# Head of a feed-forward and convolution backbone: all eight sums of the first unit ahead of the column sums, and its row turned ahead of the spread of the root

## The chip, the cores and the metric

The program runs on the eight cores of one Trainium2 chip. Each core has a TensorE (matmuls), a VectorE, a ScalarE, a GpSimd and a SyncE that issues transfers; each engine works through its own queue in order and meets the others by semaphores. The cores do not wait for one another in this program. The metric is the device time in microseconds of one execution, which the slowest core sets.

## The reference, cut to what matters

Two layers of a macaron block over 512 tokens of 1024 channels. What the head of the kernel computes is the input of the first feed-forward: the tokens' root-mean-square norm, scaled and shifted by vectors that come from a conditioning vector c through a linear map.

```python
m = jnp.split((silu_c @ w_mod[i] + b_mod[i])[:, None, :], N_MOD, axis=-1)
h = h + 0.5 * m[2] * swiglu(modulate(rms_norm(h), m[0], m[1]), w_ff_in[i, 0], w_ff_out[i, 0])

def rms_norm(x):    # x * rsqrt(mean(x*x) + EPS)
def modulate(h, shift, scale):    # h * (1 + scale) + shift
```

After it come a Fourier mixer or a convolution module by layer, and a second feed-forward each.

## The kernel before

Every core first computes the whole first feed-forward of layer 0 for all 512 tokens (stage A, up to about 380 us), and from there on only its own tokens. Channels lie on the 128 partitions, in `KD = 8` chunks `k`; tokens run along the free dimension. Each fp32 product is made of three matmuls of halves: `a_hi` and `a_lo` are the high and the low part of the modulated chunk, `w_hi` and `w_lo` those of the weights. The order of each engine's work is written out by hand, engine by engine.

The head, up to about 37 us, prepares chunk after chunk of `a_hi` and `a_lo`. Two strands meet in it.

*The root.* The squares of x are summed over the chunks into `sq_sum`. TensorE sums them over the partitions (the column sums, four matmuls by a column of ones into bank 6, semaphore `s_tok`), ScalarE takes the root (`tok_std`), VectorE inverts it and writes it on four diagonals (`diag`, which lie in `tmp_b`), and TensorE spreads these over all partitions by a matmul with ones (semaphore `s_rstd_b`). VectorE then multiplies all eight chunks by the spread root (`normed`).

*The modulation of chunks 0 and 1.* The unit `first_unit`, loaded in two halves of four chunks each (`s_unit_in`), holds the columns of `w_mod` for shift and scale of the first two chunks. `first_unit_sums(ks)` multiplies chunk after chunk by silu(c) and sums them in bank 7. ScalarE copies one row of the sum (`first_row`, which lies in `tmp_b` too), TensorE turns it into columns by four matmuls with a single one, and VectorE adds the bias (`first_unit_columns`, semaphore `s_mod`). The other six chunks get shift and scale from dots on VectorE (`head_dot`).

`keep_warm(n)` issues `n` matmuls of ones whose result nobody reads. On ScalarE, `silu_b` (silu(c) spread over the partitions, for the dots) and `first_hi` (the high parts of the first weights) stand in the same queue as the root and the copy of the row. On VectorE, the queue after the root is `normed(0,1)`, `first_lo` twice, `normed(2,3)`, `first_unit_columns`, `normed(4..7)`, and then the dots with a_lo chunk by chunk.

TensorE's main work starts with chunk 0: eight matmuls with `a_hi`, then four with `a_lo`, which wait for `s_a`.

Of the kernel before, what the change touches and what calls it, by code (L numbers as in the profile page):

```python
# [27 lines left out]
ACT = mybir.ActivationFunctionType  # L28

P = 128  # L30
# [89 lines left out]
def hybrid_backbone(nc, x_pairs, c, head_pairs, ring_pairs, w_mod_first, first_halves, first_units, units, dft_tables, columns, out):  # L120
    T = x_pairs.shape[3]
    KD = 2 * x_pairs.shape[0]
# [14 lines left out]
    DIRECT = 2  # L137
# [67 lines left out]
    for u in range(RAW_SLOTS, len(NAMES)):  # L205
        _, has_unit, left = leaving.pop(0)
        while has_unit and SLOT[left] in EARLY and u >= INDEX[("conv_in", 0, 0)]:
            _, has_unit, left = leaving.pop(0)
        SLOT.append(SLOT[left] if has_unit else left)
        LOADS.append(LOADS[left] + 1 if has_unit else 1)  # L210
        BEFORE.append(left if has_unit else None)
# [18 lines left out]
    with ctx:  # L230
        def sem(name):
            return ctx.enter_context(nc.semaphore(name))
# [7 lines left out]
        ones = sb("ones", [P, P])  # L240
# [99 lines left out]
        first_row = tmp_b[0:1, 1]  # L340
# [4 lines left out]
        ps = [ctx.enter_context(nc.psum_tensor(f"bank{b}", [P, 512], F32)) for b in range(8)]  # L345
        MEAN_BANK = 6
        SPREAD_BANKS = [4, 5]
        FIRST_UNIT_BANK = 7
# [83 lines left out]
        s_first_row = sem("first_unit_row_summed")  # L432
        s_row_copy = sem("first_unit_row_copied")
        s_first_unit = sem("first_unit_summed")
# [301 lines left out]
        def _(act):  # L736
# [8 lines left out]
            def first_hi(part, ch):  # L745
                rows = slice(8 * part, 8 * part + 8)
                if part:
                    act.wait_ge(s_raw[ch], 16)
                else:
                    act.wait_ge(s_first_in[ch], 16)  # L750
                raw = raw_a[ch][:].rearrange("p (a n) -> p a n", n=P)
                act.activation(w_hi[ch][:, rows], raw[:, rows], ACT.Copy).then_inc(s_w_hi if part else s_first_hi, 1)
# [12 lines left out]
            def modulated(k):  # L765

                act.wait_ge(s_mod, max(k, 1))
                act.activation(a_hi[:, k], normed_in_a[:, k], ACT.Identity, bias=mod[:, 0, k:k + 1],
                               scale=mod[:, 0, KD + k:KD + k + 1]).then_inc(s_a_hi, 1)
                if k >= 2:  # L770
                    act.wait_ge(s_a, k - 1)
                act.activation(tmp_c[:, k % 2], normed_in_a[:, k], ACT.Identity, bias=mod[:, 0, k:k + 1],
                               scale=mod[:, 0, KD + k:KD + k + 1]).then_inc(s_a_full, 1)
# [45 lines left out]
            for k in ACT_SQUARES:  # L819
# [4 lines left out]
            act.wait_ge(s_tok, 1)  # L824
            act.activation(tok_std[:], ps[MEAN_BANK][:, 0:TC], ACT.Sqrt, bias=eps_col[:],
                           scale=1.0 / D).then_inc(s_std, 1)
            for n in range(2):
                act.wait_ge(s_spread, n + 1)
                act.activation(silu_b[:, n * MU:(n + 1) * MU], ps[SPREAD_BANKS[n]][:], ACT.Copy).then_inc(s_silu_b, 1)
            first_hi(0, 0)  # L830
            first_hi(0, 1)
            act.wait_ge(s_first_row, 1)
            act.activation(first_row, ps[FIRST_UNIT_BANK][0:1, :], ACT.Copy).then_inc(s_row_copy, 1)
            modulated(0)
            modulated(1)
            modulated(2)
# [801 lines left out]
        def _(pe):  # L1638
# [15 lines left out]
            for n in range(2):  # L1654
                pe.matmul(ps[SPREAD_BANKS[n]][:], ones[0:1, :], silu_row[:, n * MU:(n + 1) * MU], start=True, stop=True,
                          skip_group_check=True).then_inc(s_spread, 1)
            def first_unit_sums(ks):
                for k in ks:
                    if k % 4 == 0:
                        pe.wait_ge(s_unit_in[k // 4], 16)  # L1660
                    ins = pe.matmul(ps[FIRST_UNIT_BANK][:], silu_c[:, k:k + 1].to_broadcast([P, P]), first_unit[:, k],
                                    start=k == 0, stop=k == KD - 1, skip_group_check=True)
                return ins

            def keep_warm(n):

                for _ in range(n):
                    pe.matmul(ps[0][:, 0:GATE], ones[:], ones[:, 0:1].to_broadcast([P, GATE]), start=True, stop=True,
                              skip_group_check=True)

            keep_warm(12)
            pe.wait_ge(s_silu_c, 1)
            first_unit_sums(range(2))
            pe.wait_ge(s_sq_sum, KD - 1)
            for t in range(TC):
                ins = pe.matmul(ps[MEAN_BANK][:, t:t + 1], sq_sum[:, t * P:(t + 1) * P], ones[:, 0:1], start=True,
                                stop=True, skip_group_check=True)
            ins.then_inc(s_tok, 1)
            first_unit_sums(range(2, 3))
            for t in range(TC):  # L1680
                pe.wait_ge(s_diag, t + 1)
                ins = pe.matmul(ps[MEAN_BANK][:, t * P:(t + 1) * P], ones[:], diag[:, t], start=True, stop=True,
                                skip_group_check=True)
            ins.then_inc(s_rstd_b, 1)
            first_unit_sums(range(3, KD)).then_inc(s_first_row, 1)
            pe.wait_ge(s_row_copy, 1)
            for j in range(2 * DIRECT):
                ins = pe.matmul(ps[FIRST_UNIT_BANK][:, j:j + 1], first_row[:, j * P:(j + 1) * P], ones[0:1, 0:1],
                                start=True, stop=True, skip_group_check=True)
            ins.then_inc(s_first_unit, 1)  # L1690
            keep_warm(5)


# [3 lines left out]
            def first_steps(i, ch, k, start, last):  # L1697

                b = 2 * i + ch
                for s in range(2):  # L1700
                    ins = product(ps[2 * b + s][:], up_tile(w_hi, b, s, k), up_tile(w_lo, b, s, k), a_hi[:, k],
                                  a_lo[:, k], start, last)
                return ins

            pe.wait_ge(s_first, 2)
            for k in range(4):
                pe.wait_ge(s_a_hi, k + 1)
                for b in range(2):
                    for s in range(2):
                        bank = ps[2 * b + s][:]  # L1710
                        pe.matmul(bank, up_tile(w_hi, b, s, k), a_hi[:, k], start=k == 0, stop=False,
                                  skip_group_check=True)
                        pe.matmul(bank, up_tile(w_lo, b, s, k), a_hi[:, k], start=False, stop=False,
                                  skip_group_check=True)
                pe.wait_ge(s_a, k + 1)
                for b in range(2):
                    for s in range(2):
                        pe.matmul(ps[2 * b + s][:], up_tile(w_hi, b, s, k), a_lo[:, k], start=False, stop=False,
                                  skip_group_check=True)
# [7 lines left out]
            for ks in (range(4, KD - 2), range(KD - 2, KD)):  # L1727
                for i in range(2):
                    for ch in range(2):
                        pe.wait_ge(*w_ready(2 * i + ch))  # L1730
                        for k in ks:
                            pe.wait_ge(s_a, k + 1)
                            ins = first_steps(i, ch, k, False, k == KD - 1)
# [166 lines left out]
            for k in range(KD):  # L1900
                ins = pe.transpose(ps[PROJ_BANKS[k // 4]][0:WIN, k % 4 * P:(k % 4 + 1) * P], h[:, k, 0:WIN], ident[:])
# [261 lines left out]
            for half in range(2):  # L2163
                pe.wait_ge(s_ln, half + 1)
                for k in range(4):
                    kk = 4 * half + k
                    ins = pe.transpose(ps[TURN_BANKS[half]][:, k * OWN:(k + 1) * OWN],
                                       scratch_n[0:OWN, kk * P:(kk + 1) * P], ident[0:OWN, 0:OWN])
# [152 lines left out]
```

## Time and profile before

| | us |
|---|---|
| median of 2 runs (795.55 to 795.6) | 795.57 |
| the profiled execution | 795.5 |
| its span, core 6 (the slowest) | 793.6 |
| spans of the eight cores | 788.9 to 793.6 |
| TensorE busy on core 6 | 772.1 (97%) |
| VectorE busy | 680.2 (86%) |
| ScalarE busy | 400.9 (51%) |

The span runs from a core's first to its last instruction; the time of the execution is a little longer than the longest span. All moments below are counted from the start of the core's span. TensorE is busy nearly throughout, so stretches in which it waits are rare, and the largest of them lie in the first 34 us.

### The profile page before, as it was taken

To read this page: it belongs to the slowest core of one execution; us is meant where nothing else is said; L and a number is where in the kernel's file an instruction comes from. 1 tells how busy PE (TensorE), PEld (TensorE's weight loads), DVE (VectorE), ACT (ScalarE), POOL (GpSimd) and SP (SyncE) were. 2 spreads that over 40 slices of the span, in tenths; PEclk is the share of its full clock that TensorE was granted. 3 is DMA by queue.
4 is the path that set the end of the run, shared out by engine and by line. 5 is a ranking of instruction groups with operands and counts; after the bars stand their busy time and mean duration, and the time that the engine had idled before them with its cause. 6 is when DMAs were issued, how large, how long until landed. Compare 5 with 4: busy or idle time off the path is not lost.

```text
span 793.6 us, 9307 instructions; the slowest of 8 cores (788.9 to 793.6 us)
## 1 busy us (share of the span) xinstructions
PE 772.1 (97%) x3690; PEld 602.5 (76%) x3690; DVE 680.2 (86%) x790; ACT 400.9 (51%) x437; POOL 18.5 (2%) x25
## 2 busy tenths in 40 slices
PE   7899999999999999999999999999999999899996
PEld 4588888888888888887897676766667668668784
DVE  3895989879879878988999888889988799989995
ACT  3644213312212321223478677777777763369983
POOL 0000000000000000000430000000000000100000
PEclk9999999999999999999999999999999999999999
DMA  8999999989998997979629999999999983379992
GB/s 265 343 346 345 322 345 341 345 276 307 344 309 291 338 347 241 329 264 325 228 75 306 297 340 344 344 346 313 344 345 344 343 269 141 107 238 330 345 348 76
DMA packets 33036, 234.94 MB, mean 296 GB/s; under 512 B 3681, under 2 KB 3809, under 8 KB 4962
## 3 DMA queue, kind: packets, MB, share of 16 engines
q1 hardware_dynamic: 32848, 234.11, 87.6%
q8 instruction: 29, 0.48, 0.3%
q10 hardware_dynamic: 146, 0.25, 0.1%
q14 instruction: 13, 0.11, 0.0%
HBM read 234.09 MB, written 0.26 MB: 295 GB/s over the span
## 4 chain that ended last, share of the span: by engine, by line
PE 84%; DVE 7%; DMA 6%; ACT 1%; issue 0%; POOL 0%; SPq 0%; DVEq 0%
PE bank L1641 14%; PE bank L1642 14%; PE bank L1643 14%; PE bank L1993 6%; PE bank L1997 6%; PE bank L1994 6%; PE bank L1647 4%; PE bank L1649 4%; PE bank L1648 3%; DMA raw_unit<-units 3%; PE bank L2030 2%; PE bank L2031 2%; DMA mod_first_in_w<-mod_first 2%; PE bank L1925 2%; DMA ring_blocks<-ring_pairs 2%; DVE ring_blocks L1137 1%
## 5 line engine op out<-in xcount | busy, mean ns | idle before, releaser
L1166 DVE TENSOR_TENSOR set_lo<-raw_unit,set_hi 128x2048 fp32r<-128x2048 f32 x87 | 195.2, 2284 | 0.2
L810 ACT ACTIVATE set_hi<-raw_unit 128x2048 fp32r<-128x2048 f32 x87 | 165.1, 1912 | 27.3 <-PE bank L1649 14.1
L1137 DVE SCALAR_TENSOR_TENSOR ring_blocks<-ring_blocks,silu_b 128x1024 f32<-128x1024 f32 x136 | 161.2, 1218 | 2.2 <-DMA ring_blocks<-ring_pairs 2.1
L1641 PE MATMUL bank<-a_hi,w_hi 128*128 128x512 f32 x336 | 130.7, 389 | 0.0
L1642 PE MATMUL bank<-a_hi,w_lo 128*128 128x512 f32 x336 | 130.7, 389 | 0.0
L1643 PE MATMUL bank<-a_lo,w_hi 128*128 128x512 f32 x336 | 130.7, 389 | 0.0
L783 ACT ACTIVATE tmp_a<-bank 128x512 f32<-128x512 f32 x22 | 13.1, 597 | 144.9 <-PE bank L1643 144.9
L1993 PE MATMUL bank<-set_hi,x_split 128*96 128x512 f32 x208 | 82.5, 396 | 1.9 <-ACT x_split L1012 1.9
L1994 PE MATMUL bank<-set_lo,x_split 128*96 128x512 f32 x208 | 81.7, 393 | 0.0
L1133 DVE TENSOR_TENSOR w_lo<-raw_a,w_hi 128x2048 fp32r<-128x2048 f32 x31 | 70.9, 2286 | 5.5 <-ACT w_hi L762 5.5
L1643 PEld LDWEIGHTS bank<-a_lo,w_hi 128*128 128x128 f32 x336 | 63.1, 188 | 13.2
L1641 PEld LDWEIGHTS bank<-a_hi,w_hi 128*128 128x128 f32 x336 | 63.1, 188 | 13.0
L1642 PEld LDWEIGHTS bank<-a_hi,w_lo 128*128 128x128 f32 x336 | 63.1, 188 | 13.0
L1641 PE MATMUL bank<-p_hi,w_hi 128*128 128x512 f32 (+1 forms) x192 | 71.5, 372 | 0.4 <-DVE h L1267 0.4
L1642 PE MATMUL bank<-p_hi,w_lo 128*128 128x512 f32 (+1 forms) x192 | 71.3, 371 | 0.0
L1643 PE MATMUL bank<-p_lo,w_hi 128*128 128x512 f32 (+1 forms) x192 | 71.3, 371 | 0.0
L790 ACT ACTIVATE p_hi<-tmp_b 128x512 fp32r<-128x512 f32 x22 | 13.9, 632 | 91.4 <-PE bank L1643 71.2
L762 ACT ACTIVATE w_hi<-raw_a 128x2048 fp32r<-128x2048 f32 x31 | 58.6, 1905 | 0.0
L1997 PE MATMUL bank<-set_hi,x_split 128*96 128x512 f32 x208 | 56.6, 394 | 0.0
L1267 DVE SCALAR_TENSOR_TENSOR h<-bank,half_gate,h 128x512 f32<-128x512 f32 x48 | 35.5, 748 | 20.1 <-PE bank L1643 19.9
L1993 PEld LDWEIGHTS bank<-set_hi,x_split 128*96 128x96 f32 x208 | 33.5, 161 | 16.5 <-issue 2.4
L1997 PEld LDWEIGHTS bank<-set_hi,x_split 128*96 128x96 f32 x208 | 33.5, 161 | 14.3
(230 smaller groups left out, 1234.2 us busy)
## 6 DMA issues: line engine op xcount, KB each, us to landing
raw_unit<-units SPq DMA_DIRECT2D x90, 1024.0 KB, 12.2
ring_blocks<-ring_pairs SPq DMA_DIRECT2D x64, 1024.0 KB, 10.7
raw_a<-first_units SPq DMA_DIRECT2D x31, 1024.0 KB, 10.9
raw_unit_late<-units SPq DMA_DIRECT2D x10, 1024.0 KB, 12.6
gate_rows<-units SPq DMA_DIRECT2D x8, 1024.0 KB, 12.7
conv_memory<-units SPq DMA_DIRECT2D x7, 1024.0 KB, 13.1
ring_blocks<-head_pairs SPq DMA_DIRECT2D x4, 1024.0 KB, 25.0
h<-x_pairs SPq DMA_DIRECT2D x4, 512.0 KB, 8.8
```

The lines of the kernel that those rows point to most:

```text
L762: act.activation(w_hi[n % W_BUFS][:].rearrange("p a n -> p (a n)"), raw_a[n % RAW_A][:], ACT.Copy).then_inc(w_hi_ready(n)[0], 1)
L810: act.activation(set_of(v)[0][:], whole_of(v)[:], ACT.Copy).then_inc(s_unit_hi, 1)
L1133: dve.tensor_tensor(lo, raw_a[n % RAW_A][:], hi.bitcast(F32), ALU.subtract).then_inc(w_ready(n)[0], 1)
L1137: dve.scalar_tensor_tensor(out=blk, in0=blk, scalar=1.0, in1=silu_b[:], op0=ALU.mult, op1=ALU.mult, accum_out=mod_dot[:, column:column + 1 ...
L1166: dve.tensor_tensor(lo[:], whole_of(v)[:], hi[:].bitcast(F32), ALU.subtract).then_inc(s_unit, 1)
L1267: dve.scalar_tensor_tensor(out=h[:, d], in0=ps[4 + d % 4][:], scalar=half_gate[:, 0, d:d + 1], in1=h[:, d], op0=ALU.mult, op1=ALU.add).the ...
L1641: pe.matmul(bank, wh, xh, start=start, stop=False, skip_group_check=True)
L1642: pe.matmul(bank, wl, xh, start=False, stop=False, skip_group_check=True)
L1643: return pe.matmul(bank, wh, xl, start=False, stop=stop, skip_group_check=True)
L1993: pe.matmul(bank[0:WIN, :], x_hi[:, kk], wh[:, at], start=kk == 0, stop=False, skip_group_check=True)
L1994: pe.matmul(bank[0:WIN, :], x_hi[:, kk], wl[:, at], start=False, stop=False, skip_group_check=True)
L1997: ins = pe.matmul(bank[0:WIN, :], x_lo[:, kk], wh[:, at], start=False, stop=kk == KD - 1, skip_group_check=True)
```

## The change

On TensorE, the eight matmuls of the first unit's sums are issued in one go ahead of the column sums, where before two stood ahead of the column sums, one ahead of the spread of the root and five behind it. The four matmuls that turn the row stand ahead of the spread, where before they stood behind the sums. Of the twelve warm-up matmuls ahead of the sums eight are left. On ScalarE, the copy of the row comes right after the root; before, it came behind the two copies of the spread silu and the two first weight copies. The queues of VectorE, GpSimd and SyncE are the same.

```diff
@@ scalar
             act.activation(tok_std[:], ps[MEAN_BANK][:, 0:TC], ACT.Sqrt, bias=eps_col[:],
                            scale=1.0 / D).then_inc(s_std, 1)
+            act.wait_ge(s_first_row, 1)
+            act.activation(first_row, ps[FIRST_UNIT_BANK][0:1, :], ACT.Copy).then_inc(s_row_copy, 1)
             for n in range(2):
...
             first_hi(0, 0)
             first_hi(0, 1)
-            act.wait_ge(s_first_row, 1)
-            act.activation(first_row, ps[FIRST_UNIT_BANK][0:1, :], ACT.Copy).then_inc(s_row_copy, 1)
             modulated(0)
@@ tensor
-            keep_warm(12)
+            keep_warm(8)
             pe.wait_ge(s_silu_c, 1)
-            first_unit_sums(range(2))
+            first_unit_sums(range(KD)).then_inc(s_first_row, 1)
             pe.wait_ge(s_sq_sum, KD - 1)
...
             ins.then_inc(s_tok, 1)
-            first_unit_sums(range(2, 3))
+            pe.wait_ge(s_row_copy, 1)
+            for j in range(2 * DIRECT):
+                ins = pe.matmul(ps[FIRST_UNIT_BANK][:, j:j + 1], first_row[:, j * P:(j + 1) * P], ones[0:1, 0:1],
+                                start=True, stop=True, skip_group_check=True)
+            ins.then_inc(s_first_unit, 1)
             for t in range(TC):
                 pe.wait_ge(s_diag, t + 1)
...
             ins.then_inc(s_rstd_b, 1)
-            first_unit_sums(range(3, KD)).then_inc(s_first_row, 1)
-            pe.wait_ge(s_row_copy, 1)
-            for j in range(2 * DIRECT):
-                ins = pe.matmul(ps[FIRST_UNIT_BANK][:, j:j + 1], first_row[:, j * P:(j + 1) * P], ones[0:1, 0:1],
-                                start=True, stop=True, skip_group_check=True)
-            ins.then_inc(s_first_unit, 1)
             keep_warm(5)
```

TensorE's queue from the warm-up to the warm-up behind the spread, before. A line is an instruction, the semaphores that it waits for stand in brackets; the sums are the lines on `mod_first_in_w`, the column sums those on `sq_sum`, the spread those of 128x128, the turn the others on `tmp_b`.

```order
L1668 MATMUL bank<-ones 128x256 x12
L1661 MATMUL bank<-mod_first_in_w,silu_c 128x512 [waits first_unit_half_loaded0,silu_c_ready]
L1661 MATMUL bank<-mod_first_in_w,silu_c 128x512
L1676 MATMUL bank<-ones,sq_sum 128x1 [waits x_squares_added]
L1676 MATMUL bank<-ones,sq_sum 128x1 x3
L1661 MATMUL bank<-mod_first_in_w,silu_c 128x512
L1682 MATMUL bank<-tmp_b,ones 128x128 [waits rstd_diag_ready] x4
L1661 MATMUL bank<-mod_first_in_w,silu_c 128x512
L1661 MATMUL bank<-mod_first_in_w,silu_c 128x512 [waits first_unit_half_loaded1]
L1661 MATMUL bank<-mod_first_in_w,silu_c 128x512 x3
L1688 MATMUL bank<-ones,tmp_b 128x1 [waits first_unit_row_copied]
```

Of the sums two stand ahead of the column sums, one ahead of the spread and five behind it. The same place after the change:

```order
L1668 MATMUL bank<-ones 128x256 x8
L1661 MATMUL bank<-mod_first_in_w,silu_c 128x512 [waits first_unit_half_loaded0,silu_c_ready]
L1661 MATMUL bank<-mod_first_in_w,silu_c 128x512 x3
L1661 MATMUL bank<-mod_first_in_w,silu_c 128x512 [waits first_unit_half_loaded1]
L1661 MATMUL bank<-mod_first_in_w,silu_c 128x512 x3
L1676 MATMUL bank<-ones,sq_sum 128x1 [waits x_squares_added]
L1676 MATMUL bank<-ones,sq_sum 128x1 x3
L1681 MATMUL bank<-ones,tmp_b 128x1 [waits first_unit_row_copied]
L1681 MATMUL bank<-ones,tmp_b 128x1 x3
L1686 MATMUL bank<-tmp_b,ones 128x128 [waits rstd_diag_ready] x4
```

All eight sums, and with them the wait for the second half of the unit, now stand ahead of the column sums, and the wait for the copied row ahead of the spread.

ScalarE's queue behind the table load for the root, before.

```order
L825 ACTIVATE tok_std<-bank,eps_col 128x4 [waits token_sums]
L829 ACTIVATE silu_b<-bank 128x512 [waits silu_spread_in_banks] x2
L752 ACTIVATE w_hi<-raw_a 128x1024 [waits first_set_early_rows_loaded0]
L752 ACTIVATE w_hi<-raw_a 128x1024 [waits first_set_early_rows_loaded1]
L833 ACTIVATE tmp_b<-bank 1x512 [waits first_unit_row_summed]
```

The copy of the row stands last. The same place after the change:

```order
L825 ACTIVATE tok_std<-bank,eps_col 128x4 [waits token_sums]
L828 ACTIVATE tmp_b<-bank 1x512 [waits first_unit_row_summed]
L831 ACTIVATE silu_b<-bank 128x512 [waits silu_spread_in_banks] x2
L752 ACTIVATE w_hi<-raw_a 128x1024 [waits first_set_early_rows_loaded0]
L752 ACTIVATE w_hi<-raw_a 128x1024 [waits first_set_early_rows_loaded1]
```

The copy of the row has moved up by four instructions.

## Rows read from the trace of the kernel before

**Rows 1.** The cores: span, and mean granted clock of TensorE.

```profile
core 2: 793.5 us, clock 0.996
...
core 6: 793.6 us, clock 1.000
```

**Rows 2.** Chain of waits, core 6, head: start, length, what.

```profile
3.11 13.54 DMA mod_first_in_w<-mod_first
...
36.50 1.20 PE bank L1718 x4
```

**Rows 3.** Busy times, core 6: length, PE, PEld, DVE, ACT, POOL, PEclk, DMA.

```profile
38.00:380.00 342.00, 341.61 (x1507) 282.57 (x1506) 291.95 (x409) 93.23 (x90) 0.00 (x0) 1.00 0.95 319
```

**Rows 4.** TensorE in order of time, core 6: start, length, line, idle before.

```profile
16.78 1.95 PE L1661 MATMUL bank<-mod_first_in_w,silu_c 128*128 128x512 f32 x4 [0.70 <-DMA mod_first_in_w<-mod_first]
18.57 0.95 PE L1676 MATMUL bank<-ones,sq_sum 128*128 128x1 f32 x8
...
20.41 1.16 PE L1682 MATMUL bank<-tmp_b,ones 128*128 128x128 f32 x8
21.40 4.46 PE L1661 MATMUL bank<-mod_first_in_w,silu_c 128*128 128x512 f32 x10
26.54 1.05 PE L1688 MATMUL bank<-ones,tmp_b 1*128 1x1 f32 x8 [0.68 <-ACT tmp_b L833]
27.52 2.44 PE L1668 MATMUL bank<-ones 128*128 128x256 f32 x10
29.61 0.58 PE L1711 MATMUL bank<-a_hi,w_hi 128*128 128x512 f32 x1
...
33.41 1.20 PE L1718 MATMUL bank<-a_lo,w_hi 128*128 128x512 f32 x4 [1.60 <-DVE a_lo L1187]
```

**Rows 5.** The unit's tile, core 6: issues with their starts, time to landing.

```profile
L649 SPq DMA_DIRECT2D mod_first_in_w<-mod_first x2: 448/512/576, 3.1 to 3.6; - x2
...
DMA to landing us min/median/max: 13.5/14.6/15.6
```

**Rows 6.** ScalarE in order of time, core 6.

```profile
19.56 0.26 ACT L825 ACTIVATE tok_std<-bank,eps_col 128x4 f32<-128x4 f32 x1 [4.62 <-PE bank L1676]
19.72 1.08 ACT L829 ACTIVATE silu_b<-bank 128x512 f32<-128x512 f32 x2
20.67 2.25 ACT L752 ACTIVATE w_hi<-raw_a 128x1024 fp32r<-128x1024 f32 x2
25.90 0.59 ACT L833 ACTIVATE tmp_b<-bank 1x512 f32<-1x512 f32 x1 [2.97 <-PE bank L1661]
27.92 0.81 ACT L768 ACTIVATE a_hi<-normed_in_a,mod 128x512 fp32r<-128x512 f32 x1 [1.44 <-DVE mod L1183]
```

**Rows 7.** VectorE in order of time, core 6.

```profile
21.60 1.28 DVE L1217 TENSOR_TENSOR normed_in_a<-h,bank 128x512 f32<-128x512 f32 x2 [0.66 <-PE bank L1682]
...
25.08 1.28 DVE L1217 TENSOR_TENSOR normed_in_a<-h,bank 128x512 f32<-128x512 f32 x2
27.72 0.16 DVE L1183 TENSOR_TENSOR mod<-bank,cols 128x4 f32<-128x4 f32 x1 [1.37 <-PE bank L1688]
```

**Rows 8.** The same tile, and the column sums on TensorE, core 2.

```profile
L649 SPq DMA_DIRECT2D mod_first_in_w<-mod_first x2: 597/668/738, 3.1 to 3.7; - x2
...
DMA to landing us min/median/max: 11.9/13.6/15.3
...
17.72 0.95 PE L1676 MATMUL bank<-ones,sq_sum 128*128 128x1 f32 x8
```

**Rows 9.** Busy times in two stretches near the end, core 2.

```profile
774.00:777.40 3.40, 1.75 (x13) 1.52 (x12) 3.03 (x4) 3.05 (x6) 0.00 (x0) 1.00 0.36 152
777.40:780.90 3.50, 3.50 (x11) 2.78 (x10) 2.35 (x3) 0.36 (x2) 0.00 (x0) 0.51 0.00 0
```

**Rows 10.** Busy times in a stretch of the head, core 6.

```profile
28.00:34.00 6.00, 4.40 (x20) 3.36 (x20) 5.97 (x11) 4.06 (x6) 0.00 (x0) 1.00 0.95 322
```

**Rows 11.** VectorE at the end of stage A, core 6.

```profile
371.43 1.23 DVE L1137 SCALAR_TENSOR_TENSOR ring_blocks<-ring_blocks,silu_b 128x1024 f32<-128x1024 f32 x1 [1.61 <-DMA ring_blocks<-ring_pairs]
```

## The prediction

> **What bounds the kernel now.** I read the cores first: the time is set by core 6 (span 793.6), with core 2 0.1 us behind it [rows 1]. The profiled execution took 795.5, so 1.9 us lie around the span of the slowest core, and it stands 0.07 under the median of the runs, 795.57. I work against 795.5. Second, the chain of waits: it begins with the load of the first unit, and from 36.50 on it runs on TensorE [rows 2]. Third, the busy times: between 38 and 380 us TensorE is busy for 341.61 of 342.00 us [rows 3]. In that stretch nothing makes up for a late start: each microsecond by which TensorE begins its main work later is a microsecond at 380, unless a wait further down takes it back. So the question is only when the first matmuls on a_lo can run, which TensorE does at 33.41 after 1.60 us of waiting for VectorE [rows 4].
>
> What makes that moment, read backwards on core 6: the a_lo of chunk 0 stands on VectorE behind a long queue of normed chunks, first weights and block dots, which began at 21.60, as soon as the root was spread, and stopped once, 1.37 us, for the turned sums of the first unit at 27.72 [rows 7]. So two inputs feed VectorE: the spread root (at 21.6) and the turned sums (at 27.7). The change makes the second early and the first late.
>
> **The change, part by part (core 6).**
>
> *The sums.* Ten of the sixteen instructions of the unit's sums took 4.46, the last of them 0.59 with its tail, so 0.43 each [rows 4]. Sixteen in one go are 6.9. They can't start before the first half of the unit has landed: the chain has this load from 3.11 for 13.54, to 16.65 [rows 2], and TensorE starts the sums at 16.78 [rows 4]. The second half is issued at 3.6 and takes 15.6, to 19.2 [rows 5], before its turn at 16.8 + 8 x 0.43 = 20.2, so it costs nothing here. The sums end at 16.8 + 6.9 = 23.7, and the column sums start there instead of at 18.57: **+5.1**. Until now only four of the sixteen instructions stood ahead of the column sums; the other twelve ran while VectorE and ScalarE worked on the root, that is, for nothing.
>
> *The turn ahead of the spread.* The column sums take 0.95 [rows 4] and end at 24.65. The root follows at 24.7 (it came 0.04 behind them, 0.26 long), and ScalarE's copy of the row starts some 0.16 behind it, as the next instruction of that engine did, and takes 0.59 [rows 6]: to 25.45. TensorE's turn starts 0.05 later, as it did at 26.54, and holds the engine 0.98, until the warm-up rows started at 27.52 [rows 4]: 25.5 to 26.5. The scaled diagonal, without the turn, would let the spread start 0.89 after the column sums (19.52 to 20.41) [rows 4], at 25.5. So the spread waits a further **+1.0**. Spread 1.16 long [rows 4], normed chunks start at 27.65 instead of 21.60: +6.05, the two terms together.
>
> *The wait that goes.* VectorE's 1.37 for the turned sums [rows 7] vanishes, since they are ready at 26.5 and VectorE asks for them only 4.8 after the spread (21.60 to 25.08 + 1.28), at 32.4: **-1.37**. What was covered is next late at once, the spread itself.
>
> *ScalarE's queue.* The copy moves ahead of the two copies of the spread silu and the two first weight copies; all four stand behind the root as before, and the root is late. The weight copies end near 28.6 (25.4 + 1.1 + 2.1, the lengths of the rows at 19.72 and 20.67) [rows 6], while VectorE comes to the first of them at 28.9 at the earliest, 27.65 and the 1.28 of two normed chunks [rows 7]: nothing, with little in hand. The DMA issues don't move: SP and POOL have the same rows in both orders.
>
> *Four warm-up matmuls fewer.* Eight rows of some 0.24 (2.44 for ten) [rows 4], 1.95 us off TensorE. On core 6 it waited 0.70 for the load afterwards, so now it waits 2.65: no gain, since the load decides.
>
> The shift of VectorE's queue, and so of a_lo, is 5.1 + 1.0 - 1.4 = **+4.7**, and with it 795.5 + 4.7 = 800.2. On core 2 the second half lands at 3.7 + 15.3 = 19.0, eight rows after it end at 22.5, and the column sums stood at 17.72 [rows 8]: +4.8 in place of 5.1, the rest as above. It remains 0.1 to 0.4 behind core 6.
>
> *The clock.* Low work on TensorE has a price in this trace. On core 2, from 774.0 to 777.4 the engine was busy 1.75 of 3.40, and then the granted clock was 0.51, that is 1.2 GHz, for 3.5 us of full work [rows 9]. That costs half of the stretch, 1.7. Against it stands core 6 from 28 to 34: 1.6 us of waiting, 4.40 of 6.00 busy, granted 1.00 throughout [rows 10]. After the change the engine has, from 23.7 to 26.5, only sixteen one-column rows; then spread and warm-up until 29.9; then nothing until a_hi of chunk 0, which comes 4.7 later than its 27.92 + 0.81 [rows 6], at 33.4: 3.5 idle, where it had none (the warm-up ended as a_hi's matmuls began, 29.61) [rows 4]; then eight matmuls, and again 2.4 idle (1.60 + 4.7, less the 3.85 by which those eight start late). Work is some 5 of 14 us. That is nearer to core 2's 774 to 777 than to core 6's 28 to 34, so I take one slow stretch that lies on work which TensorE can't make up: **+1.7**. Bounds: zero, when it falls into the waiting, and 3.4, when the sums or the spread are hit as well.
>
> The Trainium skill, TensorE: Matmul & The Clock Gate, section What's actually happening, says that the slow clock is the default and activity releases it, so that an engine left without work falls back. By that rule the warm-up rows taken out and all three gaps count against the change, and the time would be near 803.6; the trace agrees on core 2 and does not on core 6's 1.6 us.
>
> Sum: 795.5 + 5.1 + 1.0 - 1.4 + 1.7 = **801.9**.
>
> **The rivals.**
>
> *The late start alone, 800.2.* The slow stretches fall into the waits (all of 29.9 to 38 is mostly waiting) or don't occur. For it: [rows 10]. Against: three gaps in a row, eight cores, and the slowest one counts.
>
> *Two slow stretches on the path, 803.6.* One on the sums or the spread (core 6 now idles 2.65 ahead of the sums), one on the main work: 800.2 + 2 x 1.7.
>
> *Part of it given back, 798.6 to 800.3.* VectorE waits 1.61 for blocks from memory at 371.43 [rows 11]; if that load comes at a fixed time, a later engine waits less: 1.6 off either sum. Against: its issue waits for blocks that VectorE itself frees, so it moves along.
>
> *Not slower, 794.1.* If the sums were done before the column sums are due, only the 1.37 would remain and the time would be 795.5 - 1.4. It decides at 18.57: sixteen rows of 0.43 have to start by 11.7, and the halves to land by 11.6 and 15.0 in place of 16.65 and 19.2. Core 2's loads, at most 15.3 from 3.7, are as late [rows 8]. Nothing in the change touches the loads.
>
> **How the numbers follow.** Forecast (one slow stretch) 0.50; late start alone 0.25; two slow stretches 0.13; part given back 0.08; not slower 0.03; the rest, 0.01, something else. The range must hold 8 in 10: from the late start alone with half a microsecond of scatter in the landing times, 799.6, to two slow stretches, 804.0. Outside it are the not-slower case, most of what is given back, and the tail of the slow stretches. Two per cent are 15.9 us, about what a measurement of this kernel can tell from no change, and more than half of the whole head: faster by that 0.01, within it 0.98, slower 0.01.
>
> **What would show it.** On core 6: the column sums start near 23.7, not 18.6; the turn runs ahead of the spread, near 25.5; the normed chunks start near 27.6; VectorE has no wait ahead of the mod columns, which come near 32.4; the first matmul on a_lo near 38.1. The granted clock between 23 and 45 us shows a stretch at 0.5. Wrong would make it: sums that start much earlier than 16, which only an earlier landing gives; TensorE waits after 40 us that shrink; or column sums that do not stand behind all sixteen rows.

## The result, and the profile after

The changed kernel takes 802.06 us (median of 11 runs, 800.28 to 804.04) against 795.57 before (median of 10 runs); the ratio is 1.0079 (95%: 1.0065 to 1.0092). Forecast were 801.9, within 799.6 to 804.0. So the change makes the kernel some 6.5 us slower, and the turned row, though 1.6 us earlier, is not what anybody waits for any more. Some executions of each kernel run at a lower clock on whole dies and take longer; the ratios leave these out, and three runs below stand without a ratio, since the kernel before took 817 us in this way on their chip.

The profiled execution took 800.64, near the lower end of the changed kernel's times. Its cores, span and granted clock of TensorE, against [rows 1]:

```profile
core 4: 798.7 us, clock 0.994
...
core 6: 798.1 us, clock 0.995
core 7: 794.2 us, clock 0.995
```

The slowest core is now core 4, not core 6, and no core comes to a clock of 0.999, where six did before. TensorE on core 4 in order of time (start, length, line, operation, idle before), which answers to [rows 4] (a matmul on fp32 stands as two instructions, so the eight sums are x16):

```profile
15.52 7.10 PE L1661 MATMUL bank<-mod_first_in_w,silu_c 128*128 128x512 f32 x16 [2.25 <-DMA mod_first_in_w<-mod_first]
22.46 0.95 PE L1676 MATMUL bank<-ones,sq_sum 128*128 128x1 f32 x8
24.23 1.28 PE L1681 MATMUL bank<-ones,tmp_b 1*128 1x1 f32 x8 [0.82 <-ACT tmp_b L828]
25.44 2.08 PE L1686 MATMUL bank<-tmp_b,ones 128*128 128x128 f32 x8
27.31 2.83 PE L1668 MATMUL bank<-ones 128*128 128x256 f32 x10
33.37 0.47 PE L1709 MATMUL bank<-a_hi,w_hi 128*128 128x512 f32 x1 [3.23 <-ACT a_hi L768]
...
37.91 1.57 PE L1716 MATMUL bank<-a_lo,w_hi 128*128 128x512 f32 x4 [2.44 <-DVE a_lo L1187]
39.27 0.63 PE L1709 MATMUL bank<-a_hi,w_hi 128*128 128x512 f32 x1
...
42.36 1.09 PE L1716 MATMUL bank<-a_lo,w_hi 128*128 128x512 f32 x4
...
45.11 1.07 PE L1716 MATMUL bank<-a_lo,w_hi 128*128 128x512 f32 x4
```

All sixteen rows of the sums stand ahead of the column sums, which start at 22.46. The turn runs ahead of the spread, and the spread took 2.08 instead of 1.16. The idle times of 3.23 and 2.44 are the two that the prediction had as 3.5 and 2.4. Busy times by stretch on the same core (length; PE, PEld, DVE, ACT and POOL with their counts; granted clock; DMA share; GB/s) say why the spread and the matmuls after 38 are long:

```profile
24.80:28.30 3.50, 3.50 (x16) 3.30 (x16) 0.77 (x3) 2.22 (x3) 0.00 (x0) 0.51 0.98 311
28.30:38.50 10.20, 4.53 (x20) 3.19 (x19) 10.16 (x17) 4.15 (x6) 0.00 (x0) 1.00 1.00 337
38.50:41.90 3.40, 3.40 (x10) 2.63 (x9) 3.37 (x8) 3.40 (x4) 0.00 (x0) 0.51 1.01 345
42.00:380.00 338.00, 338.00 (x1493) 279.84 (x1492) 287.22 (x401) 91.20 (x89) 0.00 (x0) 1.00 0.95 312
```

Twice the granted clock was 0.51, that is 1.2 GHz. The second stretch lies wholly on the main work. From 42 to 380 TensorE is busy without a break, as in [rows 3], so what was lost by then stays lost. VectorE and ScalarE on core 4, against [rows 6, 7]:

```profile
27.56 1.28 DVE L1217 TENSOR_TENSOR normed_in_a<-h,bank 128x512 f32<-128x512 f32 x2 [2.73 <-PE bank L1686]
...
32.23 0.15 DVE L1183 TENSOR_TENSOR mod<-bank,cols 128x4 f32<-128x4 f32 x1
```

```profile
23.44 0.26 ACT L825 ACTIVATE tok_std<-bank,eps_col 128x4 f32<-128x4 f32 x1 [9.31 <-PE bank L1676]
23.61 0.57 ACT L828 ACTIVATE tmp_b<-bank 1x512 f32<-1x512 f32 x1
...
32.41 0.81 ACT L768 ACTIVATE a_hi<-normed_in_a,mod 128x512 fp32r<-128x512 f32 x1 [5.39 <-DVE mod L1183]
```

VectorE no longer waits ahead of the mod columns. It waits 2.73 for the spread root instead, and its whole queue begins only then, at 27.56.

The tables below hold means over the eight cores, each moment from the start of its core's span. "a_lo 0" and "a_lo 3" are the first matmuls on a_lo of chunks 0 and 3; "rest" is from a_lo 3 to the end of the span; "low clock" counts the cores that show a stretch at half clock in the head.

| | column sums | normed | a_hi 0 | a_lo 0 | a_lo 3 | rest | low clock |
|---|---|---|---|---|---|---|---|
| before | 17.58 | 20.63 | 28.63 | 32.44 | 41.10 | 749.96 | 0 |
| after | 22.22 | 26.44 | 32.26 | 36.79 | 46.66 | 749.93 | 8 |

The loss is complete at 47 us: 4.35 at a_lo 0 and 5.56 at a_lo 3. The rest is unchanged to 0.03.

### The profile page after: what moved, and what is told of

Same layout as the page of the kernel before. It is cut to its first block, busy times and chain, and to the rows that moved or that the text cites. A ratio compares the mean times of both kernels' runs of the same rounds, so it can differ in the third digit from the quotient of the medians.

```text
span 798.7 us, 9291 instructions; the slowest of 8 cores (794.2 to 798.7 us)
## 1 busy us (share of the span) xinstructions
PE 773.0 (97%) x3682; PEld 603.6 (76%) x3682; DVE 680.1 (85%) x790; ACT 400.8 (50%) x437; POOL 18.5 (2%) x25
## 4 chain that ended last, share of the span: by engine, by line
PE 87%; DVE 6%; DMA 5%; ACT 1%; issue 0%; POOL 0%; SPq 0%; DVEq 0%
PE bank L1641 15%; PE bank L1642 15%; PE bank L1643 15%; PE bank L1991 6%; PE bank L1995 6%; PE bank L1992 6%; PE bank L1647 4%; PE bank L1649 3%; PE bank L1648 3%; DMA raw_unit<-units 3%; PE bank L2028 2%; PE bank L2029 2%; PE bank L1923 2%; DMA mod_first_in_w<-mod_first 2%; DVE set_lo L1166 1%; PE bank L2111 1%
## 5 line engine op out<-in xcount | busy, mean ns | idle before, releaser
L810 ACT ACTIVATE set_hi<-raw_unit 128x2048 fp32r<-128x2048 f32 x87 | 165.1, 1913 | 27.6 <-PE bank L1649 14.0
```

What stands on the lines that cost most here:

```text
L810: act.activation(set_of(v)[0][:], whole_of(v)[:], ACT.Copy).then_inc(s_unit_hi, 1)
```

## The experiments

**The turn behind the spread again.** Everything else as in the changed kernel.

```diff
-            pe.wait_ge(s_row_copy, 1)
-            (the four matmuls of the turn)
             for t in range(TC):
                 pe.wait_ge(s_diag, t + 1)
...
             ins.then_inc(s_rstd_b, 1)
+            pe.wait_ge(s_row_copy, 1)
+            (the four matmuls of the turn)
             keep_warm(5)
```

> The changed kernel with the turn of the row put back behind the spread of the root; the eight sums stay ahead of the column sums. Theory (the root is late by the sums, 5.1, and by the turn, 1.0): the normed chunks start 4.1 after the column sums minus 1.0, that is 3.1 behind them instead of 4.2; VectorE still finds the turned sums ready; the first matmul on a_lo comes 1.0 earlier than with the whole change, and the time is near 801.0. Rival (the spread is paced by VectorE's diagonals, so the turn ahead of it is free): nothing moves, 802.1. Rival (the turn becomes the late one): VectorE waits ahead of the mod columns, and the time stays at 802 or grows.

Measured: 799.46, ratio 1.0055 (1.0035 to 1.0076). TensorE on core 4:

```profile
22.80 0.95 PE L1676 MATMUL bank<-ones,sq_sum 128*128 128x1 f32 x8
24.64 1.16 PE L1681 MATMUL bank<-tmp_b,ones 128*128 128x128 f32 x8 [0.89 <-DVE tmp_b L1213]
25.73 1.05 PE L1686 MATMUL bank<-ones,tmp_b 1*128 1x1 f32 x8
```

The spread waits 0.89 for the diagonal, as the prediction had it without the turn, and the normed chunks come at 25.41 on the mean core instead of 26.44. The cleanest measure of the turn is the stretch from the column sums to the normed chunks: 3.03 here, 3.94 on the five cores of the changed kernel whose clock was full there, so 0.9. The time fell by 2.6, more than that. On the mean core a_lo 3 came at 45.19, 1.47 earlier than in the changed kernel, of which 0.44 is less time lost to the clock (on cores 0, 2 and 6 the low stretch fell ahead of a_lo 0). The remaining microsecond is within the scatter of the runs; the intervals of the two ratios overlap. The turned row is needed by VectorE only behind the second pair of normed chunks, so behind the spread it is early enough.

**Four sums ahead of the column sums, from the kernel before.**

```diff
-            first_unit_sums(range(2))
+            first_unit_sums(range(4))
...
-            first_unit_sums(range(2, 3))
+            first_unit_sums(range(4, 5))
...
-            first_unit_sums(range(3, KD)).then_inc(s_first_row, 1)
+            first_unit_sums(range(5, KD)).then_inc(s_first_row, 1)
```

> The kernel before, with four sums ahead of the column sums instead of two, one between column sums and spread, three behind (before: 2, 1, 5); twelve warm-ups, turn and copy where they were. Theory (VectorE's queue takes the later of two things, the spread root plus 4.8 and the turned sums): the column sums come 1.7 later, the turned sums come when they came, VectorE's wait of 1.37 is used up first, and the first a_lo moves by some 0.3 to 0.5 only: 796.0. Rival (each sum ahead of the column sums costs its 0.86): +1.7, 797.3. Rival (the loss of the change comes from warm-ups and clock, the order of the sums costs nothing): 795.6 with no move of a_lo.

Measured: 797.15, ratio 1.0021 (1.0008 to 1.0033). The column sums and the normed chunks came 1.55 to 1.57 later, four instructions' worth, but the first a_lo only 0.09, since VectorE's wait for the turned sums is gone: 10.35 lie between the normed chunks and a_lo 0 on the mean core, 11.81 before. By the moments of a_lo 0 the theory held; the time did not, and the reason was in neither expectation. TensorE on core 3:

```profile
31.12 0.40 PE L1713 MATMUL bank<-a_hi,w_lo 128*128 128x512 f32 x1
33.38 1.25 PE L1718 MATMUL bank<-a_lo,w_hi 128*128 128x512 f32 x4 [1.86 <-DVE a_lo L1187]
34.42 0.63 PE L1711 MATMUL bank<-a_hi,w_hi 128*128 128x512 f32 x1
34.85 0.63 PE L1713 MATMUL bank<-a_hi,w_lo 128*128 128x512 f32 x1
```

And its busy times in the next stretch:

```profile
34.40:37.80 3.40, 3.40 (x9) 2.67 (x8) 3.37 (x8) 3.40 (x4) 0.00 (x0) 0.50 1.04 366
```

The a_hi matmuls stand 0.43 apart instead of 0.23. Behind an idle time of 1.86 us, 0.26 more than the 1.60 of [rows 4], the clock fell. All eight cores wait 1.85 to 1.90 there; on six the clock falls, at 32.5 to 34.4, and on cores 1 and 4 it does not. Before, all eight waited 1.59 to 1.64 and it fell on none. On the mean core a_lo 3 is 1.03 late though a_lo 0 is not.

**The gaps of the changed kernel filled.** Matmuls of ones, whose result nobody reads, are put in: two behind the column sums, seven more behind the spread, four between a_hi and a_lo of chunk 0.

```diff
             ins.then_inc(s_tok, 1)
+            keep_warm(2)
...
-            keep_warm(5)
+            keep_warm(12)
...
+                if k == 0:
+                    pe.wait_ge(s_silu_b, 2)
+                    keep_warm(4, SPREAD_BANKS[0])
```

> The changed kernel with matmuls of ones, whose result nobody reads, put into the three gaps of TensorE: two ahead of the turn, twelve instead of five behind the spread, four between the a_hi and the a_lo matmuls of chunk 0 (these into a bank that is free then). Theory with the clock (the slow stretches cost 1.7 on the slowest core): the granted clock stays at 1.00 from the warm-up to 45 us on all cores or nearly all, the third group of a_lo matmuls comes 5.6 after the first as before (39.35 less 33.41 is 5.94 on core 6), and the time falls to 800.2 to 800.6. Rival (the clock costs nothing that counts, the loss is the late root alone): 802.1 as with the change. Rival (the fillers are themselves in the way of the spread or of a_hi): a_lo later, 802.5 or more.

Measured: 800.28, ratio 1.0065 (1.0041 to 1.0089). TensorE on core 4, and its busy times over the whole head:

```profile
22.87 0.95 PE L1676 MATMUL bank<-ones,sq_sum 128*128 128x1 f32 x8
23.68 1.11 PE L1668 MATMUL bank<-ones 128*128 128x256 f32 x4
24.73 1.05 PE L1682 MATMUL bank<-ones,tmp_b 1*128 1x1 f32 x8
25.71 1.16 PE L1687 MATMUL bank<-tmp_b,ones 128*128 128x128 f32 x8
...
34.62 1.90 PE L1668 MATMUL bank<-ones 128*128 128x256 f32 x8
37.25 1.19 PE L1720 MATMUL bank<-a_lo,w_hi 128*128 128x512 f32 x4 [0.73 <-DVE a_lo L1187]
```

```profile
14.00:46.00 32.00, 29.95 (x126) 21.41 (x125) 23.90 (x41) 15.84 (x20) 0.00 (x0) 1.00 1.00 338
```

The granted clock is 1.00 in the head of all eight cores, and the spread takes 1.16 again. The first a_lo comes at 36.71 on the mean core, as in the changed kernel (36.79), but a_lo 3 at 45.38 instead of 46.66. That splits the loss of 5.56: 4.28 is the late root, 1.28 the clock. The split is one of moments in the traces; the ratios with and without the filling, 1.0065 and 1.0079, lie within each other's intervals.

**Twelve warm-up matmuls instead of eight** in the changed kernel.

```diff
-            keep_warm(8)
+            keep_warm(12)
```

> The changed kernel with the twelve warm-ups ahead of the sums put back. Theory (the load decides when the sums start): the sums start when the load has landed or up to 0.7 later on cores where the warm-ups run past it, the column sums as late as with the change, 802.1 to 802.6. Rival (the four missing warm-ups are what costs, by a clock that falls before the sums): 800.3 or less, and the sums or the spread quicker than with the change.

Measured: 801.98, ratio 1.0079 (1.006 to 1.0097); all cores still show the low clock. So the four warm-ups taken out are not what lowered it. But TensorE on core 4 shows something that the prediction had otherwise:

```profile
7.99 7.28 PE L1668 MATMUL bank<-ones 128*128 128x256 f32 x24
15.11 7.03 PE L1661 MATMUL bank<-mod_first_in_w,silu_c 128*128 128x512 f32 x16
21.98 0.95 PE L1676 MATMUL bank<-ones,sq_sum 128*128 128x1 f32 x8
```

The sums follow the last warm-up without a wait for the load, as on all cores but core 5. On the mean core they start at 15.91 and the column sums at 22.84; with eight warm-ups at 15.19 and 22.22. Taking four out made the sums 0.7 earlier. The time does not show it within some 1.5 us.

**The other way round: the columns of the first unit last on VectorE**, in the kernel before.

```diff
-            first_unit_columns()
             normed(range(4, KD))
+            first_unit_columns()
```

> The kernel before, with one line moved on VectorE: the turned sums of the first unit are taken (mod columns) behind all eight normed chunks instead of behind the first four. Theory (VectorE's queue is what the first a_lo waits for; its 1.37 of waiting for the turned sums is filled by the 2.47 of four normed chunks): the mod columns come 1.1 later and a_hi with them, about when the warm-up ends, but the dots and the first a_lo come 1.2 earlier (31.2 instead of 32.4 in the mean over the cores), TensorE's gap ahead of a_lo shrinks to some 0.4, no slow stretch; 794.4, ratio 0.9985. Rival (a_hi of chunk 0 is now late and TensorE waits there instead): first a_lo unchanged or later, 795.6 or more.

Measured: 796.31, without a ratio; the same kernel has one further down. In the trace a_lo 0 came at 31.07, 1.37 earlier than before, and a_lo 3 at 39.74.

**One sum ahead of the column sums, with the columns last.**

```diff
-            first_unit_sums(range(2))
+            first_unit_sums(range(1))
...
-            first_unit_sums(range(2, 3))
+            first_unit_sums(range(1, 2))
...
-            first_unit_sums(range(3, KD)).then_inc(s_first_row, 1)
+            first_unit_sums(range(2, KD)).then_inc(s_first_row, 1)
```

> The same as the columns taken last, and on TensorE the opposite of the change: one sum ahead of the column sums instead of two, one between them and the spread, six behind the spread. Theory (the column sums stood behind the second sum for 0.1 to 0.9 by core): the root and the normed chunks come 0.1 to 0.8 earlier, 0.5 on most, the turned sums stay in time for VectorE, and the first a_lo comes 0.5 earlier still: 793.9, ratio 0.998. Rival (the slow clock: TensorE has less to do ahead of the column sums, or the turned sums come late): granted clock 0.5 in the head, 795 or more.

Measured: 796.78, without a ratio. The expectation missed: a_lo 0 came at 31.59, 0.52 later than with two sums ahead. The column sums moved up by 0.30 only, and the turn went from 25.62 to 26.41. TensorE on core 2:

```profile
16.33 1.02 PE L1661 MATMUL bank<-mod_first_in_w,silu_c 128*128 128x512 f32 x2
17.85 1.05 PE L1676 MATMUL bank<-ones,sq_sum 128*128 128x1 f32 x8 [0.50 <-DVE sq_sum L1202]
...
26.77 1.05 PE L1688 MATMUL bank<-ones,tmp_b 1*128 1x1 f32 x8 [0.68 <-ACT tmp_b L833]
27.75 2.44 PE L1668 MATMUL bank<-ones 128*128 128x256 f32 x10
29.84 0.59 PE L1711 MATMUL bank<-a_hi,w_hi 128*128 128x512 f32 x1
```

With two instructions ahead the column sums wait 0.50 for VectorE's sum of the squares, so nothing more is to be had there. The turn, now behind twelve instructions, pushes the warm-up of 2.44 and with it a_hi's matmuls. The means have core 4 in them, whose clock fell at 19.3 and whose a_lo 0 came at 33.05; the other seven stand at 31.38, still later than with two sums ahead.

**Four sums ahead, gap filled.** The kernel with four sums ahead, and three filling matmuls between a_hi and a_lo of chunk 0.

```diff
+                if k == 0:
+                    pe.wait_ge(s_silu_b, 2)
+                    keep_warm(3, SPREAD_BANKS[0])
```

> The kernel with four sums ahead of the column sums, and three matmuls of ones between the a_hi and the a_lo matmuls of chunk 0, where TensorE waited 1.86 and where the granted clock fell on six cores. Theory (there the order of the sums moved the first a_lo by 0.1 and all the rest of its loss, 1.0, was the slow stretch behind that gap): granted clock 1.00 in the head, the third and fourth group of a_lo matmuls where the kernel before has them (41.1 in the mean) or 0.2 later, time as before, 795.6 to 796.0. Rival (the loss was the order of the sums): 797.2 again.

Measured: 816.59, with no ratio. Up to 36 us all cores have the full clock, and a_lo 0 stands at 32.36.

**The columns last, again.** The same kernel as above, on another chip.

> The same kernel as the one that takes the turned sums behind all eight normed chunks, again, for its time beside the kernel before. In its first profile the first a_lo stood at 31.07 in the mean over the cores, 1.37 ahead of the kernel before. Theory (a start of the main work 1.4 earlier is a time 1.4 less): ratio 0.9983. Rival (given back further down): ratio 1.000.

Measured: 795.4, ratio 0.9991 (0.9981 to 1.0000). VectorE and TensorE on core 6:

```profile
20.05 1.28 DVE L1217 TENSOR_TENSOR normed_in_a<-h,bank 128x512 f32<-128x512 f32 x2 [0.66 <-PE bank L1682]
...
23.67 3.67 DVE L1217 TENSOR_TENSOR normed_in_a<-h,bank 128x512 f32<-128x512 f32 x6
27.25 0.16 DVE L1183 TENSOR_TENSOR mod<-bank,cols 128x4 f32<-128x4 f32 x1
...
29.81 0.68 DVE L1187 TENSOR_TENSOR a_lo<-tmp_c,a_hi 128x512 fp32r<-128x512 f32 x1
```

```profile
30.55 1.20 PE L1718 MATMUL bank<-a_lo,w_hi 128*128 128x512 f32 x4
```

VectorE's wait is gone, and TensorE's 1.60 ahead of a_lo with it (no idle time stands behind the row). On the mean core a_lo 3 comes 1.39 earlier than before, but the rest is 0.58 longer, and on the slowest core 1.06 longer (core 0, 752.58, against 751.52 of core 6 before). The interval holds both the 0.9983 of the theory and the rival's 1.000, so the time does not decide between them; where part of the gain may go the last section tells.

**One sum ahead and two warm-ups behind the turn.** The kernel with one sum ahead, and

```diff
-            keep_warm(5)
+            keep_warm(2)
```

> The kernel with one sum ahead of the column sums and the columns taken last, with two warm-ups behind the turn instead of five. With five, TensorE came to a_hi of chunk 0 at 29.5 in the mean, 0.6 later than with two sums ahead, because the sixth sum behind the spread pushed the turn and the warm-ups, and the first a_lo waited for those eight a_hi matmuls. Theory (that was the warm-ups' 1.3): a_hi at 28.9, first a_lo at 30.8 to 30.9, 0.2 ahead of the kernel with two sums ahead: ratio 0.998. Rival (the gap that opens lets the clock fall): granted 0.5 between 28 and 35 on several cores, ratio 1.000.

Measured: ratio 1.0001 (0.9991 to 1.0012). a_hi 0 comes at 28.98 instead of 29.52, so the warm-up had indeed delayed it; but on cores 0, 2 and 4 the clock fell in the head, and a_lo 3 stands at 40.16, no better than with five.

**Four sums ahead, gap filled, again.**

> The same kernel as the one with four sums ahead and the gap filled, again, for its time beside the kernel before; its first profile had the fourth group of a_lo matmuls at 41.19 in the mean (before 41.10, without the fillers 42.13) and no slow stretch of the granted clock in the head before 36. Theory (all that four sums ahead cost was the slow stretch): ratio 1.000, against 1.0021 without the fillers. Rival: 1.002 again.

Measured: 796.83, ratio 1.0003 (0.9993 to 1.0013), against 1.0021 without the filling. TensorE on core 3:

```profile
30.14 1.47 PE L1668 MATMUL bank<-ones 128*128 128x256 f32 x6
32.16 1.20 PE L1721 MATMUL bank<-a_lo,w_hi 128*128 128x512 f32 x4 [0.56 <-DVE a_lo L1187]
```

On seven cores the clock stays at 1.00 through the head. The intervals of the two ratios overlap, so the times alone do not settle it. The moments do: from a_lo 0 to a_lo 3 all eight cores take 8.65 to 8.70, as before (8.66), where six of them took 9.9 without the filling. So the cost of four sums ahead was the clock, and the late root was paid for by VectorE's wait.

The moments of the experiments, as in the table above; "turn" is the moment at which it starts (before 25.56, after 23.99).

| | turn | normed | a_lo 0 | a_lo 3 | rest | low clock | ratio |
|---|---|---|---|---|---|---|---|
| turn behind | 25.30 | 25.41 | 35.76 | 45.19 | 749.88 | 8 | 1.0055 |
| four ahead | 25.40 | 22.18 | 32.53 | 42.13 | 749.64 | 6 | 1.0021 |
| gaps filled | 24.18 | 26.36 | 36.71 | 45.38 | 750.02 | 0 | 1.0065 |
| twelve warm-ups | 24.61 | 27.10 | 37.45 | 47.20 | 749.52 | 8 | 1.0079 |
| columns last, again | 25.53 | 20.60 | 31.03 | 39.71 | 750.54 | 0 | 0.9991 |
| one ahead, two warm-ups | 26.17 | 20.35 | 31.42 | 40.16 | 750.87 | 3 | 1.0001 |
| four ahead, filled, again | 26.04 | 22.82 | 33.17 | 41.84 | 749.97 | 1 | 1.0003 |

The mean of the last line has one core in it (7) whose clock fell at 21.8 and whose a_lo 0 came at 35.70; the other seven stand at 32.81.

## Why the prediction held, and which of its steps missed

*What sets the time.* Right: the moment at which a_lo can start carried through. The rest from a_lo 3 on did not change, so no part was given back, and that rival falls. VectorE's wait at [rows 11] came 4.2 later on core 6, at 375.65, and was 0.91 instead of 1.61, but TensorE was busy all through it.

*The sums, +5.1.* The mechanism held, the size was a little too large: +4.64 on the mean core. Sixteen instructions took 6.94 on core 4 until the column sums started, against 6.9. On core 6, for which the moments were forecast, the sums began at 15.07 instead of 16.78, since the first half of the unit landed earlier in this run; so the column sums, the normed chunks and a_lo 0 came at 21.96, 26.74 and 37.09, against 23.7, 27.6 and 38.1.

*Four warm-ups fewer, no gain.* This step failed. It was read from core 6, the one core on which TensorE waited for the load [rows 4]. On the other seven cores the sums of the kernel before follow the warm-ups without a wait; on core 1:

```profile
16.42 1.88 PE L1661 MATMUL bank<-mod_first_in_w,silu_c 128*128 128x512 f32 x4
```

There the warm-ups decided, and eight instead of twelve brought 0.7 on the mean core. With twelve the column sums came 5.26 later than before (22.84 against 17.58), close to the 5.1; with eight, 4.64.

*The turn ahead of the spread, +1.0.* Right: 0.9 when it is moved back.

*The wait that goes, -1.37.* Right: no wait is left. Ahead of the mod columns VectorE waited 0.21 to 1.37 by core before; but between the normed chunks and a_lo 0 lay 11.81 on every core, and 10.35 after, so the term is 1.46 on all of them. Where the wait for the turned sums was short, VectorE had waited elsewhere first, on core 0 for 0.63 on the first weights. The three terms gave +4.7 for a_lo 0; measured are +4.35 on the mean core: 4.64 and 0.9, less 1.46, and 0.3 for the slow clock on the spread of cores 4, 6 and 7. With the clock held at full the ratio was 1.0065, some +5.2 with an interval from 3.3 to 7.1, against the +4.7 forecast for the late start alone.

*The clock, +1.7.* The step held in kind, and the size was 0.4 too large. All cores show stretches at half clock between 24.8 and 42, which cost 1.28 on the mean core (a_lo 3 with the gaps filled and without). They were not one stretch of 3.4 us each: on core 0 the clock stood at 0.50 for 6.7 us, of which TensorE was busy 4.74, and on core 5 for 10.1. Why 3.4 us on the main work cost less than their half, on core 4: the matmuls of chunks 1 and 2 have slack. Before, the a_lo of chunks 0 to 3 on core 6 start at 33.41, 36.50, 39.35 and 42.07, 3.09, 2.85 and 2.72 apart, and 2.72 is what twelve matmuls without a wait take. After, on core 4, the steps are 4.45, 2.75 and 2.72: the half microsecond in which TensorE had waited for VectorE is used up first. 9.92 less 8.66 is 1.26, or 1.7 less 0.5. Core 4 has two low stretches, and the first, on the turn and the spread, cost another 1.16 (turn to normed 3.33, against 2.17 on core 0, whose clock was full there); so the rival with two stretches came true on this core, at 2.4 in place of 3.4. The prediction cited the Trainium skill, TensorE: Matmul & The Clock Gate, section What's actually happening, for the slow clock as the default from which activity frees the engine; the trace agrees, on all eight cores and in the filled kernel, which stays at full clock. The removal of warm-ups, which by that rule counted against the change as well, did not matter here: with the twelve put back the clock fell on all eight cores too.

*The total.* The forecast of +6.4 met +6.5 partly by chance: the terms on the mean core add up to 5.6 and the profiled executions lie 5.1 apart (800.64 against 795.5), while the medians lie 6.5 apart. Which cores the low clock hits differs from run to run; the microsecond between was not traced to one place.

*Not slower.* Fell for the reason given: the sums can't start before the load, for which TensorE waited 2.25 on core 4.

## What to carry to other kernels

Of two inputs that one engine waits for, ask which one the longer queue hangs on before making the other earlier: here a wait worth 1.46 us was bought off by delaying eleven microseconds of queued work by nearly six. Work that another engine's wait hides is free where it stands, and costs its whole length once it is moved onto the path. And read such a term from more than the slowest core: on seven of eight cores another thing decided when the sums start.

## What the runs showed of the hardware

Short idle times cost TensorE its clock. With four sums ahead all eight cores were idle for 1.85 to 1.90 us ahead of a_lo 0, and on six of them 3.4 us at 1.2 GHz followed; before, all eight were idle for 1.59 to 1.64 in the same place, and on none the clock fell. With three filling matmuls in that place it fell there on no core; on core 7 it had fallen earlier, at 21.8.

The end of a core goes with its neighbour's. Of the cores 0 and 1, 2 and 3, 4 and 5, 6 and 7, the one that reaches a_lo 3 later takes some 2.5 us longer from there to its end (1.0 to 4.6): so in 41 of the 44 pairs of eleven profiles, and in the other three the two are within 0.05 us at a_lo 3. The kernel before, busy times from 760 us to the end, on core 6:

```profile
760.00:793.60 33.60, 27.16 (x122) 19.70 (x120) 22.73 (x22) 16.84 (x19) 0.00 (x0) 1.00 0.53 188
```

and on core 7:

```profile
760.00:789.20 29.20, 24.60 (x113) 18.05 (x111) 20.44 (x20) 14.81 (x18) 0.00 (x0) 0.97 0.48 163
```

TensorE is idle for 6.4 us on core 6 and for 4.6 on core 7. What ScalarE waited for on core 6 from 755 on (in all, times, longest):

```profile
ACT set_hi L810 <- DMA gate_rows<-units: 1.5, 1, 1.5
...
ACT set_hi L810 <- DMA raw_unit<-units: 1.1, 2, 0.5
```

Core 7 has no such wait. With the columns last, cores 0 and 1 stand at 6.8 and 4.8 us of idle time, and core 0 waits 3.6 for the same loads, core 1 0.8. So in these two pairs the later core waits for its last loads, and what a quicker head wins may be lost to them on the core that sets the time. That reading is from the traces; it was not tried by an experiment, and why the loads come late on that core stays open.
